# Head loop of a two-layer decoder trunk: projections and value products in other units, probabilities of the query groups in separate tiles, and scores that are computed negated and scaled

**Profile.** One profiled execution on the slowest core, in us unless ns is written; L12 is line 12 of the kernel. 1 busy time (PEld: TensorE's weight loads), 2 busy tenths in 40 slices (PEclk: granted clock), 3 DMA queues, 4 the chain that ended last, 5 costly groups with the idle time before them and its releaser, 6 DMA issues. The chain is left out here.

```text
span 2272.9 us, 26253 instructions
## 1 busy us (share of the span) xinstructions
PE 1916.0 (84%) x9109; PEld 1503.6 (66%) x9110; DVE 1378.1 (61%) x1999; ACT 900.0 (40%) x1319; POOL 125.4 (6%) x180
## 2 busy tenths in 40 slices
PE   2999998995499999994777899897991799999980
PEld 2677797453388888883766676675551688888870
DVE  4787795335267877665446566663334565758775
ACT  4321123221256666553223343432111465647651
POOL 0000000000200000002210000000003000000005
PEclk9999998996699999997898899998995899999995
DMA  6687673003668888868200000004006576778877
GB/s 226 209 319 261 240 278 116 28 28 141 248 222 301 321 301 300 297 234 312 95 33 17 17 6 12 12 10 158 37 28 247 195 293 225 291 272 318 312 274 287
DMA packets 165900, 427.27 MB, mean 188 GB/s; under 512 B 15740, under 2 KB 33409, under 8 KB 165761
## 3 DMA queue, kind: packets, MB, share of 16 engines
q1 hardware_dynamic: 137116, 319.81, 38.8%
q10 hardware_dynamic: 15274, 54.63, 6.3%
q0 software_dynamic: 13440, 51.91, 6.3%
HBM read 347.10 MB, written 79.22 MB: 188 GB/s over the span
## 5 line engine op out<-in xcount | busy, mean ns | idle before, releaser
L1309 DVE TENSOR_TENSOR w_l<-raw,w_h 128x1024 fp32r<-128x1024 f32 x392 | 453.0, 1217 | 63.8 <-ACT w_h L799 63.6
L799 ACT ACTIVATE w_h<-raw 128x1024 fp32r<-128x1024 f32 x392 | 382.4, 1049 | 192.1 <-PE ps L1570 91.3
L1570 PE MATMUL ps<-w_h,rowsT_h 128*128 128x512 f32 x768 | 305.0, 397 | 4.7 <-DVE rowsT_l L1313 4.7
L1570 PE MATMUL ps<-w_h,rowsT_l 128*128 128x512 f32 x768 | 301.1, 392 | 0.0
L1570 PE MATMUL ps<-w_l,rowsT_h 128*128 128x512 f32 x768 | 300.6, 391 | 0.0
L1570 PE MATMUL ps<-w_h,hidT_h 128*128 128x512 f32 x400 | 161.6, 404 | 12.2 <-DVE hidT_l L1317 12.2
L1570 PE MATMUL ps<-ring,hT_h 128*128 128x512 f32 x512 | 163.1, 400 | 7.3 <-DVE hT_l L1061 7.3
L1570 PEld LDWEIGHTS ps<-w_h,rowsT_h 128*128 128x128 f32 x768 | 145.2, 189 | 34.3 <-DVE rowsT_l L1313 5.5
L1570 PEld LDWEIGHTS ps<-w_h,rowsT_l 128*128 128x128 f32 x768 | 145.0, 189 | 30.7
L1570 PEld LDWEIGHTS ps<-w_l,rowsT_h 128*128 128x128 f32 x768 | 145.2, 189 | 28.9
L1570 PE MATMUL ps<-w_l,hidT_h 128*128 128x512 f32 x400 | 157.3, 393 | 0.0
(11 more groups left out here) (287 smaller groups left out, 3001.4 us busy)
## 6 DMA issues: line engine op xcount, KB each, us to landing
raw<-in_exp_w_gate SPq DMA_DIRECT2D x64, 1024.0 KB, 8.4
raw<-in_exp_w_up SPq DMA_DIRECT2D x64, 1024.0 KB, 7.9
raw<-in_exp_w_down SPq DMA_DIRECT2D x64, 1024.0 KB, 10.8
ada_t<-in_ada_wT SPq DMA_DIRECT2D x96, 512.0 KB, 5.3
rows<-sorted_rows ACTq DMA_DIRECT2D x52, 512.0 KB, 6.3
sorted_rows<-y_sb ACTq DMA_DIRECT2D x52, 512.0 KB, 6.8
sorted_rows<-rt POOLq DMA_DIRECT2D x8, 2240.0 KB, 9.7
xr<-in_x SPq DMA_DIRECT2D x16, 512.0 KB, 10.4
```

What stands on the lines that cost most here:

```text
L799: nc.scalar.activation(part_h[n][:, c, :], raw[n][:, c, :], ACT.Copy).then_inc(m.hi[n], 1)
L1309: V.tensor_tensor(part_l[n][:, c, :], raw[n][:, c, :], part_h[n][:, c, :].bitcast(F32), ALU.subtract).then_inc(m.lo[n], 1)
L1570: return nc.tensor.matmul(dst, w, x, start=first, stop=last)
```

**Timings so far.**

- time, median of 3 runs: 2279.34 us (2277.98 to 2283.14)
- the profiled execution's own time: 2274.68 us
- its span in the profile: 2272.9 us
- mean granted clock of TensorE: 0.927 of full speed
- PE busy: 1916.0 us (84%)
- DVE busy: 1378.1 us (61%)
- ACT busy: 900.0 us (40%)
- first and last exponential of the head loop (L973): 1260.2 and 1567.6 us

**Computes.**

```python
def mla_attention(q_nope, q_rope, k_nope, k_rope, v):      # q in 8 blocks of 128 rows, 8 heads
    ...
        s = (jnp.einsum("bqhd,bkhd->bhqk", qn_b, k_nope)
             + jnp.einsum("bqhr,bkr->bhqk", qr_b, k_rope)).astype(jnp.float32) * ATTN_SCALE
        s = jnp.where(k_pos[None, :] <= qp[:, None], s, NEG_INF)
        p = jax.nn.softmax(s, axis=-1).astype(v.dtype)
        return jnp.einsum("bhqk,bkhd->bqhd", p, v)

def reference(x, c, ...):
    for l in range(DEPTH):                       # DEPTH = 2
        mod = c_act @ ada_w[l] + ada_b[l]
        sh1, sc1, g1, sh2, sc2, g2 = jnp.split(mod, 6, axis=-1)
        h = modulate(x, norm1_g[l], sh1, sc1)
        if l < N_A:                              # layer 0: convolution
            mix = conformer_conv(h, ...)
        else:                                    # layer 1: latent attention
            k_nope, k_rope, v = shared_kv(x, ...)
            cq = rms_norm(h @ w_dq[j], q_norm_g[j])
            q = (cq @ w_uq[j]).reshape(Bsz, S, N_HEADS, QK_NOPE_DIM + QK_ROPE_DIM)
            q_nope = q[..., :QK_NOPE_DIM]
            q_rope = apply_rope(q[..., QK_NOPE_DIM:], cos[:, :, None, :], sin[:, :, None, :])
            mix = mla_attention(q_nope, q_rope, k_nope, k_rope, v) @ w_o[j]
        x = x + g1[:, None, :] * mix
        h = modulate(x, norm2_g[l], sh2, sc2)
        x = x + g2[:, None, :] * moe_ffn(h, ...)   # 16 experts, top 2
    return rms_norm(x, final_g)
```

**Patch.** Five things are done in the head loop. (1) `parts_at` puts the projections elsewhere: q of the second half goes from n = 4 to n = 2, the two v parts of n = 1 to n = 1 and n = 4 (even heads), those of n = 5 to n = 7 (odd heads), and the split of v's weights from n = 2 to n = 5. (2) `output` becomes `values`, which can do a part of a group's key blocks; group 1 (query blocks 4 to 7) is done in two pieces, in units 4 and 5 of odd heads and 5 and 7 of even ones, and group 0 in units 0 and 1 of the next head or in unit 0 alone. (3) The transposed probabilities of group 0 have tiles of their own. The space comes from the gate rows, which now lie at the end of the buffer and are loaded after the head loop, with the other two modulation rows. (4) The gain of q is multiplied by -1/sqrt(192) once at the start; so the mask is subtracted, the minimum is the bias of the exponential as it stands, the exponential has scale -1, and the [128, 1] multiplication on VectorE (L1517) is gone. (5) A projection waits for the low part of the last projection in its own PSUM bank, where it waited for the one before the previous projection.

```diff
--- before.py
+++ after.py
@@ -87,29 +87,46 @@
 def parts_at(h, n):
 
     parts = []
-    if n == 1 and h % 2 == 0 and h:
-        parts += [("v", h // 2, 0), ("v", h // 2, 2)]
+    if h % 2 == 0 and h:
+        parts += {1: [("v", h // 2, 0)], 4: [("v", h // 2, 2)]}.get(n, [])
     if h + 1 < NH:
-        if n == 3:
-            parts += [("k", h + 1, 1)]
-        if n == 4:
-            parts += [("q", h + 1, 1)]
-        if n == 5 and h % 2:
+        parts += {2: [("q", h + 1, 1)], 3: [("k", h + 1, 1)], 6: [("k", h + 1, 0), ("q", h + 1, 0)]}.get(n, [])
+        if n == 7 and h % 2:
             parts += [("v", (h + 1) // 2, 4), ("v", (h + 1) // 2, 6)]
-        if n == 6:
-            parts += [("k", h + 1, 0), ("q", h + 1, 0)]
     return parts
+
+
+def values_at(h, n):
+
+    pieces = []
+    if h % 2:
+        pieces += {0: [(h - 1, 0, 0, 2)], 1: [(h - 1, 0, 2, 4)], 4: [(h, 1, 0, 4)], 5: [(h, 1, 4, 8)]}.get(n, [])
+    else:
+        if n == 0 and h:
+            pieces += [(h - 1, 0, 0, 4)]
+        pieces += {5: [(h, 1, 0, 4)], 7: [(h, 1, 4, 8)]}.get(n, [])
+    return pieces
 
 
 PART_NO = {p: n + 1 for n, p in enumerate(FIRST_PARTS + [p for h in range(NH) for n in range(NT) for p in parts_at(h, n)])}
 PART_BANK = {("k", 1): 1, ("q", 1): 7, ("v", 4): 6, ("v", 6): 7, ("k", 0): 3, ("q", 0): 7, ("v", 0): 6, ("v", 2): 7}
 
 
+def bank_of(part):
+    return 2 + (PART_NO[part] - 1) % 4 if part in FIRST_PARTS else PART_BANK[part[0], part[2]]
+
+
+def last_in_bank(part):
+
+    return max([PART_NO[p] for p in PART_NO if PART_NO[p] < PART_NO[part] and bank_of(p) == bank_of(part)], default=0)
+
+
+
 def splits_at(h, n):
 
     if n == 0 and h + 1 < NH:
         return [("kq", h + 1)]
-    if n == 2 and h % 2 == 0 and h + 2 < NH:
+    if n == 5 and h % 2 == 0 and h + 2 < NH:
         return [("v", h // 2 + 1)]
     return []
 
@@ -153,7 +170,6 @@
         cols = sb("cols", NCOL)
         modc = sb("modc", 96)
         gainc = sb("gainc", 4, KD)
-        gate_row = sb("gate_row", 2, D)
         scratch = sb("scratch", D)
         cosr = sb("cosr", NT, ROPE // 2)
         sinr = sb("sinr", NT, ROPE // 2)
@@ -190,6 +206,8 @@
             assert offset + int(np.prod(shape)) <= room, (name, offset, shape, room)
             return nc.alloc_sbuf_tensor_at(name, [P, *shape], dt, offset=base + 4 * (offset + X_SIZE))
 
+        GATE_AT = (room - 2 * D) // 8 * 8
+        gate_row = at("gate_row", GATE_AT, 2, D)
         xr = at("xr", -X_SIZE, NT, D)
         modT = rt[:, 8, :]
 
@@ -275,6 +293,11 @@
         qT = [at(f"qT{n}", 2048 + S * n - X_SIZE, S, dt=F32R) for n in range(2)]
         v_two = [at(f"v_two{n}", 4096 + 2048 * n - X_SIZE, NT, 2 * P, dt=F32R) for n in range(2)]
         probsT = [at(f"probsT{n}", 24576 + 4096 * n, NT, HALF, dt=F32R) for n in range(2)]
+        probsT_first = [at("probsT_first", 21504, QG, HALF, dt=F32R)[:], at("probsT_first_lo", GATE_AT, QG, HALF, dt=F32R)[:]]
+
+        def probs_of(n, group):
+            return probsT[n] if group else probsT_first[n]
+
         w_o = [at(f"w_o{h}", (0, 1024, 2048, 3072, 15360, 16384, 17408, 34816)[h], D) for h in range(NH)]
         mix_t2 = at("mix_t2", 32768, D)
 
@@ -494,8 +517,6 @@
             uq = a["w_uq"][0].rearrange("(k p) (h n) -> p k h n", p=P, h=NH)
             for k in range(QR // P):
                 sp.dma_start(w_uqr_raw[:, k], uq[:, k, :, NOPE:]).then_inc(aw_in[2], 16)
-            for n in (0, 3):
-                sp.dma_start(gate_row[:, n // 3, :], mod_rows[1, n].partition_broadcast(P)).then_inc(row_in, 16)
             for i in range(NT):
                 sp.wait_ge(m.x, i + 1)
                 sp.dma_start(x_mid[i * P:(i + 1) * P, :], xr[:, i, :]).then_inc(mid_out, 16)
@@ -529,8 +550,8 @@
             for i in range(NT):
                 if i == QG:
                     sp.wait_ge(o_ps, 2 * NH)
-                    for n in (1, 2):
-                        sp.dma_start(mod_row[1][:, 2 - n, :], mod_rows[1, n].partition_broadcast(P)).then_inc(row_in, 16)
+                    for n, dst in enumerate((gate_row[:, 0, :], mod_row[1][:, 1, :], mod_row[1][:, 0, :], gate_row[:, 1, :])):
+                        sp.dma_start(dst, mod_rows[1, n].partition_broadcast(P)).then_inc(row_in, 16)
                 sp.dma_start(xr[:, i, :], x_mid[i * P:(i + 1) * P, :]).then_inc(x_in[i // QG], 16)
             load_first(m)
             load_experts(m)
@@ -871,7 +892,7 @@
                 kind, owner, at0 = part
                 no = PART_NO[part]
                 act_e.wait_ge(part_ps, no + 1)
-                src = ps[:, 2 + (no - 1) % 4 if part in FIRST_PARTS else PART_BANK[kind, at0], :]
+                src = ps[:, bank_of(part), :]
                 if kind == "v":
                     dst = v_two[0][:, at0:at0 + 2, :].rearrange("p j n -> p (j n)")
                 else:
@@ -971,13 +992,13 @@
                 if u >= 2:
                     act_e.wait_ge(pT_ps, u - 1)
                 nc.scalar.activation(probs[u % 2][:, 0:w], banks(2 * (u % 2))[:, 0:w], ACT.Exp, bias=sm[:, 4 + u % 4:5 + u % 4],
-                                     scale=ATTN_SCALE, accum_out=sm[:, 8 + u % 4:9 + u % 4]).then_inc(e_ok, 1)
+                                     scale=-1.0, accum_out=sm[:, 8 + u % 4:9 + u % 4]).then_inc(e_ok, 1)
 
             def probs_high(u):
                 i = ORDER[u % NT]
                 w = (i + 1) * P
                 act_e.wait_ge(pT_ps, u + 1)
-                nc.scalar.activation(probsT[0][:, 0:i + 1, i % QG * P:(i % QG + 1) * P], banks(4)[:, 0:w].rearrange("p (k n) -> p k n", n=P),
+                nc.scalar.activation(probs_of(0, i // QG)[:, 0:i + 1, i % QG * P:(i % QG + 1) * P], banks(4)[:, 0:w].rearrange("p (k n) -> p k n", n=P),
                                      ACT.Copy).then_inc(pT_h, 1)
 
             def keep_output(h, group):
@@ -991,10 +1012,9 @@
                     h, n = divmod(u - 1, NT)
                     for part in parts_at(h, n):
                         part_high(part)
-                    if n == 0 and h:
-                        keep_output(h - 1, 0)
-                    if n == QG:
-                        keep_output(h, 1)
+                    for owner, group, j0, j1 in values_at(h, n):
+                        if j1 == QG * (group + 1):
+                            keep_output(owner, group)
                     probs_high(u - 1)
                 if u < UNITS:
                     for name in splits_at(*divmod(u, NT)):
@@ -1019,6 +1039,7 @@
             ch(V.tensor_copy(cols[:, 0:NVEC], ps[:, 7, 0:NVEC]))
             V.tensor_copy(cols[:, COL_ADA_B:NCOL], ps[:, 7, COL_ADA_B:NCOL]).then_inc(vec_ok, 1)
             dve.wait_ge(vec_ok, 1)
+            ch(V.tensor_scalar(col("q_norm_g", 0, 3), col("q_norm_g", 0, 3), -ATTN_SCALE, None, ALU.mult))
 
             def normalise(dst, i):
                 return V.tensor_scalar(dst, xr[:, i, :], rstd[:, i:i + 1], None, ALU.mult)
@@ -1512,9 +1533,8 @@
                 n = (i + 1) * P
                 s = banks(2 * (u % 2))
                 dve.wait_ge(s_ok, u + 1)
-                ch(V.tensor_tensor(s[:, i * P:n], s[:, i * P:n], causal[:], ALU.add))
-                ch(V.tensor_reduce(sm[:, 12 + u % 2:13 + u % 2], s[:, 0:n], AX_X, ALU.max))
-                V.tensor_scalar(sm[:, 4 + u % 4:5 + u % 4], sm[:, 12 + u % 2:13 + u % 2], -ATTN_SCALE, None, ALU.mult).then_inc(nb_ok, 1)
+                ch(V.tensor_tensor(s[:, i * P:n], s[:, i * P:n], causal[:], ALU.subtract))
+                V.tensor_reduce(sm[:, 4 + u % 4:5 + u % 4], s[:, 0:n], AX_X, ALU.min).then_inc(nb_ok, 1)
 
             def normalised(u):
                 n = (ORDER[u % NT] + 1) * P
@@ -1525,7 +1545,7 @@
             def probs_low(u):
                 i = ORDER[u % NT]
                 dve.wait_ge(pT_h, u + 1)
-                hi, lo = (probsT[n][:, 0:i + 1, i % QG * P:(i % QG + 1) * P] for n in range(2))
+                hi, lo = (probs_of(n, i // QG)[:, 0:i + 1, i % QG * P:(i % QG + 1) * P] for n in range(2))
                 V.tensor_tensor(lo, banks(4)[:, 0:(i + 1) * P].rearrange("p (k n) -> p k n", n=P), hi.bitcast(F32), ALU.subtract).then_inc(pT_l, 1)
 
             for u in range(UNITS + 1):
@@ -1862,11 +1882,9 @@
 
             def project(part):
                 kind, owner, at0 = part
-                no = PART_NO[part]
-                if no >= 2:
-                    pe.wait_ge(part_lo, no - 1)
+                pe.wait_ge(part_lo, 1 + last_in_bank(part))
                 pe.wait_ge(split_l, SPLIT_NO["v" if kind == "v" else "kq", owner])
-                dst = ps[:, 2 + (no - 1) % 4 if part in FIRST_PARTS else PART_BANK[kind, at0], :]
+                dst = ps[:, bank_of(part), :]
                 if kind == "v":
                     for j in range(2):
                         tok = slice((at0 + j) * P, (at0 + j + 1) * P)
@@ -1937,19 +1955,20 @@
                     last = T(banks(4)[:, j * P:(j + 1) * P], probs[u % 2][:, j * P:(j + 1) * P])
                 last.then_inc(pT_ps, 1)
 
```

(19 more changed lines are left out.)

**Estimate beforehand.** TensorE was taken as close to the bound in the head loop, its idle time capping the gain at about 27 us. A good half, -14 us, plus 1 us for the gate rows gave -13 us: 2266 us, range 2255 to 2277.

**Outcome.** Run time went down by 0.54%.

The kernel after takes 2267.88 us (median; 2266.39 to 2269.78), before 2279.81 us (2277.98 to 2283.14). The ratio is 0.9946 with a 95% interval of 0.9929 to 0.9964, so 12 us or 0.5% faster. The profiled execution took 2269.78 us, its span is 2268.0 us at a mean granted clock of 0.922.

The account below looks back on a forecast made before the run.

Parts of the forecast that it names:

- TensorE is the bound and its idle time is the limit of the gain: Head loop: TensorE idles 6.8 us per two heads, so at most about 27 us can be won over four pairs.
- q's projection fills the 2.0 us wait ahead of the longest block: Head loop: q's second half moves to the unit ahead of the longest block, where TensorE idles up to 2.0 us.
- new waits of 1 to 2 us per head appear at units 4 and 5: Value pieces at units 4 and 5 wait for low parts q's projection used to cover, estimated 1 to 2 us per head.
- Cutting the value product shortens VectorE's wait behind it: Head loop: with the value product cut, VectorE waits less behind one piece, 3.2 us at worst before.
- The spreading: Head loop: moved projections and cut value products fill TensorE's waits, within a total gain of 14 us that includes VectorE's share.
- The share of the shorter VectorE chain, 4 us: One small VectorE instruction and hand-over fewer in 64 units, about 10 us of its time, 4 us counted on the path.
- At full clock: Head loop: TensorE was taken as busy 36.57 and 35.22 us of 40.10 and 38.50 over two heads, at full clock.
- The gate rows loaded after the loop, 1 us: After the head loop: gate rows land later, but their first consumer comes 10 us after those loads are issued; 1 us added.
- The time on the other side, 2284 us: If new waits for value low parts cost 2 us more per head: about 2284 us; slower by over 0.2%, chance 0.05.

**Why the prediction was right, and which of its steps missed.**

The prediction was 2266 us with a range from 2255 to 2277, and the kernel takes 2267.88 us, 12 us less than before. The main cause of the gain is that TensorE, near to being the bound in the head loop, waits less: 32.1 us idle before and 19.9 after, in a loop that went from 307.3 to 296.7 us from its first to its last exponential. (A head has eight units, 0 to 7, one for each block of 128 query rows.) Two parts of the change make it:

- With the negated scores alone, which take one instruction of 0.15 us and its hand-over from VectorE's chain in each unit, the kernel was 6.6 us faster (ratio 0.9971, 0.9960 to 0.9983).
- With the moves alone (projections, value pieces, separate tiles, wait by bank) it was 1.6 us faster, within the noise (ratio 0.9993, 0.9983 to 1.0003).
- With both it is about 12 us faster (ratio 0.9946 and, measured again, 0.9945).

By these medians the two are worth about 4 us more together than apart, though the intervals are too wide to show it by themselves. Head by head, where the clock stayed up, the parts simply add up: an odd head and an even one took 78.8 us before, 77.1 with the moves (with matmuls of no use put into the new waits, see below, so that the clock stayed up), and 75.9 with the whole change. That is 1.7 us for the moves and 1.15 for the negated scores per two heads, an estimated 7 and 4.6 us over the loop. Most of what the moves alone lost of their 7 us, they lost by the clock: four falls for one before, at 1.5 us each.

**TensorE is the bound and its idle time is the limit of the gain: right for the sum, not unit by unit.** The limit was put at 27 us, by four times two inner heads; the whole loop has 32.1 us, and 12.2 of them went.

**q's projection fills the 2.0 us wait ahead of the longest block, and new waits of 1 to 2 us per head appear at units 4 and 5: right.** The first is down to 0.6 us at most, the new ones are 1.7 us in odd heads and 1.1 us in even ones. The move of q by itself only shifts the gap: that kernel's odd heads took 39.9 us for 39.4, with a wait of 1.93 us ahead of the value product.

**Cutting the value product shortens VectorE's wait behind it: right.** With the whole change but undivided products the kernel took as long as before (ratio 1.0004). An even head took 40.59 us for 38.67, and VectorE waited 3.00 us behind the product for 0.86.

**The spreading was to win 10 of the 14 us: too much.** That is what the sum leaves for it beside the 4 us of VectorE's chain. It measured 1.6 us by itself, and it is worth some 7 us where the clock stays up.

**The share of the shorter VectorE chain, 4 us: rather small.** It measured 6.6 us alone in the timed executions, with an interval from 3.9 to 9.1 us, and 5.0 us in the loop of one trace. The prediction took VectorE, idle for a third of each head, as covered by TensorE for the greater part. But in odd heads units 0 to 4 went by VectorE and its wait for the exponential, and four of those five became 0.18 us shorter (unit 3: 3.94 to 3.75 us); in even heads it was units 0, 3, 4, 6 and 7. On average over a head TensorE was the bound, unit by unit it was not.

**"At full clock": the step that was missing.** The sum took TensorE's clock for given. With the moves alone the new wait at unit 4 was 1.93 us in the odd heads, and the granted clock fell behind it from full to half (1.2 GHz) in heads 1, 3 and 5, and in head 6 behind a wait of 1.29 us. Each fall cost 1.5 us: 12 matmuls took 4.6 us for 3.0. With 4 or 5 matmuls of no use put into those waits and nothing else changed, the clock stayed up, the odd heads went from 39.34 to 37.80 us, and the gain over before rose from 1.6 to 6.6 us. With the whole change there were 2 falls in one trace and 1 in another, for 4, which is where the two parts together gain more than the sum of each. Why there were fewer is not shown. The shorter VectorE chain cuts these waits to 1.74 and 1.1 us, but with undivided value products they were as short (1.75 and 1.1 us), and the falls came in heads 1, 3, 5 and 6 all the same. The Trainium skill (TensorE: Matmul & The Clock Gate, "A second HAM failure mode: psum-queue depth-cycling") tells of another kernel in which short idle spells between groups of matmuls make the clock oscillate; the traces here agree, with falls behind waits of 1.1 to 1.9 us.

**The gate rows loaded after the loop, 1 us: nothing measured.** Their first consumer starts 10.3 us after the first load, where before it started 10.0 us after the first load of the modulation rows, and in both kernels it waits for TensorE. From the last exponential to the end it is 705.3 us before, and 706.5 and 705.3 us in the two traces of the change.

**The time on the other side, 2284 us.** It does not follow from the 2 us more per head that it was given for: on the predicted 2266 us, eight heads make 2282. It did not come to that.

**The wait by PSUM bank.** It also frees the first projections, ahead of the loop. The rotations of q there run from 1211.3 to 1247.1 us before and from 1216.1 to 1251.8 after, 35.8 and 35.7 us, so it gave nothing there. The separate tiles and this wait were not tried by themselves.

So the total was closer than its parts, and that was luck: the spreading gave less than was counted, as the clock took part of it back, and the chain and the gate rows made up for it.

**What to carry to other kernels.**

Look at the limit unit by unit, not over the loop: an engine that is idle for a third of the time can still set the pace of half of the units. When work is moved to fill one wait of TensorE, look for the wait that it used to cover; and look at the granted clock behind it, since here a fall cost 1.5 us behind waits of 1.1 to 1.9 us. A few matmuls of no use in such a wait are a cheap test of whether the clock is what is lost.

**What the runs showed of the hardware.**

- The granted clock fell to 0.5 behind waits of TensorE as short as 1.1 us and up to 2.0 us, not at each: in the whole change a wait of 1.74 us was followed by a fall in head 5 and by none in heads 1 and 3 of the same execution. Before the change, a wait of 2.0 us ahead of eight transposes was followed by a fall in head 4 and by none in heads 2 and 6. So the length of the wait alone does not decide; what does is left open.
- Such a fall in the inner heads lasted some 3 us and cost 1.5 to 1.6 us.
